# Banded attention with the sink as a score column and two pairs of heads in flight, and a router rewritten over both token blocks at once

**Profiler page.** The page is one execution under the profiler, slowest core; times in us unless marked ns, Lnnn a source line. Parts: engine busy times, 40 slices in busy tenths (PEclk is TensorE's granted clock), DMA queues, the critical chain, the costliest instruction groups (busy, mean ns, idle before and its releaser), DMA issues.

```text
span 1707.6 us, 29356 instructions
## 1 busy us (share of the span) xinstructions
PE 1635.0 (96%) x11462; PEld 1294.7 (76%) x11462; DVE 833.2 (49%) x1397; ACT 603.8 (35%) x1019; POOL 472.2 (28%) x257
## 2 busy tenths in 40 slices
PE   7999999999999999999999999998799999999996
PEld 6898999999998799899999988887744443434332
DVE  2664457788873463888885436766501011010102
ACT  2371453443542444534444334655211111111101
POOL 1331424555543142355555342221200000000000
PEclk9999999999999999999999999999899999999998
DMA  7464634555568453455535664232979999999995
GB/s 290 149 222 154 212 109 149 185 172 184 185 177 247 165 182 118 138 180 181 177 127 161 228 190 136 98 104 102 370 297 421 421 421 422 422 421 422 421 422 212
DMA packets 85773, 401.06 MB, mean 235 GB/s; under 512 B 9520, under 2 KB 14000, under 8 KB 60848
## 3 DMA queue, kind: packets, MB, share of 16 engines
q1 hardware_dynamic: 84672, 395.81, 62.9%
q10 hardware_dynamic: 1008, 3.96, 0.6%
HBM read 394.02 MB, written 1.05 MB: 231 GB/s over the span
## 4 chain that ended last, share of the span: by engine, by line
PE 40%; issue 31%; DVE 23%; ACT 4%; POOL 1%; DVEq 1%; DMA 0%; ACTq 0%; SPq 0%; POOLq 0%
DVE wl L1199 5%; DVE cf L1517 5%; PE pw L1957 5%; PE pw L1959 5%; PE pw L1958 5%; PE pw L2270 4%; DVE hid L1533 3%; ACT wh L699 3%; DVE cf L1520 3%; PE acc L1963 2%; PE acc L1957 2%; PE acc L1959 2%; PE acc L1958 2%; PE acc L2129 2%; DVE gpad L1511 1%
## 5 line engine op out<-in xcount | busy, mean ns | idle before, releaser
L1082 POOL TENSOR_TENSOR wl<-raw,wh 128x1024 fp32r<-128x1024 f32 x157 | 388.3, 2474 | 579.9 <-ACT wh L699 576.2
L699 ACT ACTIVATE wh<-raw 128x1024 fp32r<-128x1024 f32 x314 | 325.0, 1051 | 245.3 <-PE pw L1959 108.5
L1957 PE MATMUL pw<-ah,wh 128*128 128x256 f32 x1272 | 364.4, 287 | 7.5 <-DVE gt L1690 4.0
L1958 PE MATMUL pw<-ah,wl 128*128 128x256 f32 x1272 | 359.8, 283 | 0.0
L1959 PE MATMUL pw<-al,wh 128*128 128x256 f32 x1272 | 359.7, 283 | 0.0
L1199 DVE TENSOR_TENSOR wl<-raw,wh 128x1024 fp32r<-128x1024 f32 x157 | 202.2, 1288 | 126.0 <-ACT wh L699 125.6
L1957 PEld LDWEIGHTS pw<-ah,wh 128*128 128x128 f32 x1272 | 243.6, 192 | 12.8 <-issue 10.5
L1958 PEld LDWEIGHTS pw<-ah,wl 128*128 128x128 f32 x1272 | 243.9, 192 | 0.1
L1959 PEld LDWEIGHTS pw<-al,wh 128*128 128x128 f32 x1272 | 243.8, 192 | 0.0
L1957 PE MATMUL acc<-yh,wh 128*128 128x256 f32 x672 | 194.8, 290 | 6.9 <-DVE yl L1729 2.8
L1958 PE MATMUL acc<-yh,wl 128*128 128x256 f32 x672 | 191.3, 285 | 0.0
(11 more groups left out here) (315 smaller groups left out, 2601.8 us busy)
## 6 DMA issues: line engine op xcount, KB each, us to landing
raw<-in_stream SPq DMA_DIRECT2D x358, 512.0 KB, 3.3
raw<-in_experts SPq DMA_DIRECT2D x72, 1024.0 KB, 24.8
ring_w<-in_experts SPq DMA_DIRECT2D x47, 1024.0 KB, 26.7
ring_y<-in_experts SPq DMA_DIRECT2D x36, 1024.0 KB, 24.7
ring_m<-in_experts SPq DMA_DIRECT2D x24, 1024.0 KB, 24.8
ring_h<-in_experts SPq DMA_DIRECT2D x11, 1024.0 KB, 27.5
shifted<-hpad SPq DMA_DIRECT2D x16, 177.5 KB, 4.6
mem_t<-in_mem ACTq DMA_DIRECT2D x2, 1024.0 KB, 9.2
```

Of the source, the lines that this page charges most:

```text
L699: A.done(act.activation(wh[:, s.base % SPLIT, :], raw[:, slot_of(s.base), :], ACT.Copy), w_hi)
L1082: G.done(pool.tensor_tensor(wl[:, s.base % SPLIT, :], raw[:, slot_of(s.base), :], wh[:, s.base % SPLIT, :].bitcast(F32), ALU.subtract), w_ ...
L1957: pe.matmul(dst, wh[:, s.base % SPLIT, w], hi, start=start, stop=False, **kw)
L1958: pe.matmul(dst, wl[:, s.base % SPLIT, w], hi, start=False, stop=False, **kw)
```

**Timings so far.**

| what | before |
|---|---|
| time, median of 3 runs | 1708.94 us (1707.21 to 1710.25) |
| profiled execution, its own time | 1709.44 us |
| profiled execution, span | 1707.6 us |
| TensorE busy | 1635.0 us (96%) |
| VectorE busy | 833.2 us (49%) |
| ScalarE busy | 603.8 us (35%) |
| bytes moved by DMA | 401.06 MB, mean 235 GB/s |

**Task.**

```python
def banded_attention(q, k, v, slopes, max_back, unit, sinks=None):
    ...
    scores = jnp.where(valid, scores + bias, -jnp.inf)
    m = scores.max(axis=-1)
    if sinks is not None:
        m = jnp.maximum(m, sink)
    p = jnp.exp(scores - m[..., None])
    denom = p.sum(axis=-1)
    if sinks is not None:
        denom = denom + jnp.exp(sink - m)
    out = jnp.einsum('bsngrqk,bsnkgd->bsnqgrd', p, vv) / denom
    ...

def hier_moe(h, w_group, b_group, w_router, b_router, w_e_gate, w_e_up, w_e_down):
    g_logits = hf @ w_group + b_group
    g_w = softmax(g_logits)[argmax(g_logits)]
    e_logits = (hf @ w_router + b_router)[the 8 experts of that group]
    e_w, e_idx = lax.top_k(softmax(e_logits), 2); e_w = e_w / e_w.sum()
    for e in range(32):
        out = out + gates[:, e:e+1] * ((silu(hf @ w_e_gate[e]) * (hf @ w_e_up[e])) @ w_e_down[e])

def second_block(x, ...):
    h = rmsnorm(x, g_mix); proj = h @ w_in
    mixed = sigmoid(gate_d) * (y_dil @ w_br_dil) + sigmoid(gate_s) * (y_swa @ w_br_swa)
    x = x + mixed @ w_out
    x = x + hier_moe(rmsnorm(x, g_ffn), ...)
    return rmsnorm(x, g_final)
```

**Patch.** In the attention pairs with sinks the two sink values of each head stand as columns beside the score columns, at one of two places in the row, so one maximum and one exponential with its running sum take them in; the separate minimum, the additions and the exponential of the sinks are gone. The scores, masks, maxima and exponentials of pair `m + 1` are issued before pair `m - 1` is turned, with maxima, sums and reciprocals kept twice, and `mix2` is called within a branch slab, after three of its eight column blocks.

The router multiplies the gain into its weights and takes its products from the residual `x` chunk by chunk. The VectorE steps handle both token blocks in one instruction, the chosen experts are found without the gate values, which are worked out later, and the slot positions take two matmuls where there were five with the totals. The one-hot matrix is made ahead of three of the four low parts of the tokens; the gather takes all high parts and then all low parts, into other PSUM banks, and the experts' first products wait for each bank alone. Splits of some `wout` slabs stand earlier in the programs of ScalarE and VectorE.

The diff, cut to its core (long removed passages, which the listing above shows, are left out):

```diff
 
 FILLS = [[("win", n) for n in range(46 + 3 * m, 49 + 3 * m)] for m in range(4)]
 FILLS += [[("win", n) for n in range(58, 62)], [("brd", 0), ("brd", 1)], [("brd", 2), ("brd", 3)]]
-FILLS += [[("brs", n)] for n in range(6)] + [[("brs", 6), ("brs", 7)]]
-FILLS[NH], FILLS[NH + 1:] = FILLS[NH] + FILLS[NH + 1], []
+FILLS += [[("brs", 0), ("brs", 1)]] + [[("brs", n)] for n in range(2, 6)] + [[("brs", 6), ("brs", 7)]]
 
...
         def gather_bank(j):
 
-            return j if j < 4 else 3 - j % 2
+            return (acc[0], acc[3], acc[2], acc[1])[j] if j < 4 else pw[3 - j % 2]
...
             return pw[e] if m < 4 else pw[2 + e]
+
+        def sink_row(m):
+
+            return (3 * P + 2) * (m // 2 % 2)
+
+        def scored(m, e, qt):
+
+            if m < 4:
+                return sc[:, m % 2, e, :, keys_of(qt)]
+            return sc_rows[:, m % 2, e, sink_row(m) + (P + 1) * qt:sink_row(m) + (3 * P + 2 if qt else P + 1)]
+
+        def keys_at(m, e, g, lo, hi):
+
+            if m < 4:
+                return sc[:, m % 2, e, g, lo:hi]
+            return sc_rows[:, m % 2, e, sink_row(m) + 1 + lo:sink_row(m) + 1 + hi]
...
-                    s_ap, n = sc[:, m % 2, e, 0:groups(m), keys_of(qt)], 2 * qt + e
-                    A.done(act.activation(s_ap, s_ap, ACT.Exp, bias=nmax4[:, n:n + 1], accum_out=den4[:, n:n + 1]),
-                           S("a2_exp"))
+                    s_ap, n = scored(m, e, qt), 2 * qt + e
+                    A.done(act.activation(s_ap, s_ap, ACT.Exp, bias=nmax4[m % 2][:, n:n + 1],
+                                          accum_out=den4[m % 2][:, n:n + 1]), S("a2_exp"))
+
+            def sinks_set(m):
+
+                at = sink_row(m)
+                A.done(act.activation(sc_rows[:, m % 2, :, at:at + 3 * P + 2:3 * P + 1],
+                                      sink_pair(cols[:, C0["sinks"]:C0["sinks"] + 16], m).unsqueeze(2)
+                                      .broadcast_to([P, 2, TT]), ACT.Copy), S("a2_sink"))
+
+            def mixed_out2(m):
+
+                act.wait_ge(S("a2_mixed"), before(m + 1))
+                A.done(act.activation(yh[:, m, :], pw[2][:, 0:T], ACT.Copy), S("attn2_hi"))
...
-            for m in range(NH + 1):
+            for m in range(5):
                 ahead2(m, 0)
...
+                if m == 4:
...
+                    sinks_set(5)
+                    sinks_set(6)
+                    sinks_set(7)
+                    exps(5, 0)
+                    exps(5, 1)
...
+                    mixed_out2(m - 1)
+            for m in range(5, NH + 1):
+                turned_out2(m - 1, 0)
+                if m + 3 < NH:
+                    sinks_set(m + 3)
+                if m == NH:
+                    mixed_out2(m - 1)
+                ahead2(m, 0)
+                if m < NH:
+                    mixed_out2(m - 1)
+                if m + 1 < NH:
+                    exps(m + 1, 0)
+                    exps(m + 1, 1)
+                ahead2(m, 1)
             act.dma_start(rk[:], router_in).then_inc(S("router_in"), 16)
             for c in range(KC):
                 act.wait_ge(S("mixed"), c + 1)
                 A.done(act.activation(yh[:, c, :], gt[:, c, :], ACT.Copy, scale=0.5), S("mixed_hi"))
-            row_splits("wout")
+                if c in (2, 4, 6):
+                    split(At(S0["wout"] + c // 2 - 1 + AHEAD))
+            for n in range(3, 5):
+                split(At(S0["wout"] + n + AHEAD))
...
-                    act.wait_ge(S("group_max"), q + 1)
+                    act.wait_ge(S("group_max"), 1)
...
-                                      pw[gather_bank(j.base)][:, :].rearrange("p (k e s) -> p k e s", k=2, e=4),
+                                      gather_bank(j.base)[:, :].rearrange("p (k e s) -> p k e s", k=2, e=4),
...
                 kind = HEADS2[m][0]
                 dve.wait_ge(S("a2_scores"), before(m) + g + 1)
-                if m >= 2:
+                if 2 <= m < 6:
                     dve.wait_ge(S("a2_turned"), before(m - 1))
+                elif m >= 8:
+                    dve.wait_ge(S("a2_turned"), before(m - 3))
                 for e in range(2):
                     h = heads_of(m)[e]
                     slope = SLOPES_DIL[8 * g + h] if kind == "d" else SLOPES_SWA[h]
-                    V.done(dve.scalar_tensor_tensor(sc[:, m % 2, e, g, :], masks[:, g if kind == "d" else 3, :], -slope,
+                    V.done(dve.scalar_tensor_tensor(keys_at(m, e, g, 0, 3 * P), masks[:, g if kind == "d" else 3, :], -slope,
                                                     score_bank(m, g, e)[:, 0:3 * P], ALU.mult, ALU.add), S("a2_masked"))
 
...
-                    V.done(dve.tensor_reduce(n2, sc[:, m % 2, :, 0, keys_of(qt)], AX.X, ALU.max, negate=True))
-                    V.fence()
-                    V.done(dve.tensor_tensor(n2, n2, sink_pair(nsink, m), ALU.min), S("a2_max"))
+                    dve.wait_ge(S("a2_sink"), m - 3)
+                    at, end = sink_row(m) + (P + 1) * qt, sink_row(m) + (3 * P + 2 if qt else P + 1)
+                    V.done(dve.tensor_reduce(n2, sc_rows[:, m % 2, :, at:end], AX.X, ALU.max, negate=True), S("a2_max"))
...
+            def scores_taken(m):
+
+                masked(m, 0)
+                if m == 4:
+                    gate_out(m, 0)
+                row_max(m, 0)
+                row_max(m, 1)
+
+            def probabilities(m):
+
+                dve.wait_ge(S("a2_exp"), 4 * m + 4)
+                V.fence()
+                V.done(dve.reciprocal(rec4[m % 2], den4[m % 2]))
+                V.fence()
+                scaled(m, 0, 4)
...
-                    row_max(m, 0)
-                    row_max(m, 1)
+                row_max(m, 1)
+                if m:
+                    gate_out(m, 1)
+                for qt in range(TT):
+                    dve.wait_ge(S("a2_exp"), 4 * m + 2 * qt + 2)
+                    V.done(dve.reciprocal(rec4[m % 2][:, 2 * qt:2 * qt + 2], den4[m % 2][:, 2 * qt:2 * qt + 2]))
                     V.fence()
...
+            ahead2(4, 0)
+            scores_taken(4)
+            probabilities(4)
+            for n in (1, 2):
+                ahead2(4, n)
+                gate_out(4, n)
+            ahead2(4, 3)
+            scores_taken(5)
+            gate_out(4, 3)
+            mix_lo(3)
+            for m in range(5, NH):
+                if m == 7:
+                    dve.wait_ge(S("mix_gates"), 16)
+                    branch_out("brd", 0)
+                if m + 1 < NH:
+                    scores_taken(m + 1)
+                probabilities(m)
+                mix_lo(m - 1)
+                ahead2(m, 0)
+                ahead2(m, 1)
+            mix_lo(NH - 1)
+            ahead2(NH, 0)
...
                     mixed_low(c - 1)
+                if c == 1:
+                    ahead2(NH, 1)
+                if c in (3, 5, 7):
+                    split(At(S0["wout"] + c // 2 - 1 + AHEAD))
             mixed_low(KC - 1)
-            splits(S0["wout"], 8)
+            splits(S0["wout"] + 3, 2)
...
+            dve.wait_ge(S("router_in"), 16)
+            V.done(dve.tensor_tensor(rw, rw, cols[:, C0["g_ffn"]:C0["g_ffn"] + KC].unsqueeze(2)
+                                     .broadcast_to([P, KC, 36]), ALU.mult), S("router_gained"))
+            V.done(dve.memset(zeros[:].bitcast(F32), 0.0), S("zeros"))
...
-            V.fence()
-            for c in range(KC):
+            def h_chunk(c):
+                if c == 0:
+                    V.fence()
                 V.done(dve.tensor_scalar(hf[:, c, :], x[:, c, :], col("g_ffn", c), None, ALU.mult), S("h_ready"))
+
+            for c in range(KC - 1):
+                h_chunk(c)
             norm_parts("moe")
+            h_chunk(KC - 1)
             norm_mean("moe")
 
...
+            def wide(ap, n):
+                return ap.broadcast_to([P, TT, n])
+
+            def step(ins, sem=None):
+                V.done(ins, sem)
+                V.fence()
+
+            def first_of(dst, values, best, fresh, n):
+
+                step(dve.tensor_tensor(dst, values, wide(best, n), ALU.is_equal))
+                run = count[:, 0:TT * n]
+                step(dve.tensor_tensor_scan(run, fresh, dst.rearrange("p q n -> p (q n)"), 0.0, ALU.mult, ALU.add))
+                step(dve.scalar_tensor_tensor(dst, run.rearrange("p (q n) -> p q n", q=TT), 1.0, dst,
+                                              ALU.is_equal, ALU.mult))
...
             dve.wait_ge(S("router_full"), 1)
             dve.wait_ge(rstd_ready, NORMS["moe"] + 1)
             for q in range(TT):
                 V.done(dve.scalar_tensor_tensor(lg[:, q, :], acc[1][:, 64 * q:64 * q + 36], rcol[:, q:q + 1],
                                                 cols[:, C0["r_bias"]:C0["r_bias"] + 36], ALU.mult, ALU.add))
...
             V.fence()
-            V.done(dve.tensor_scalar(chosen[:], gates[:], 0.0, None, ALU.is_gt), S("chosen"))
-            V.done(dve.memset(zeros[:].bitcast(F32), 0.0), S("zeros"))
```

(170 more changed lines are left out.)

173 lines of the change are left out of this document (42 added, 131 removed).

**Predicted.** The prediction took the expert stage as bound by its weights' DMA, ending according to when TensorE begins emptying the ring. Attention 8 us plus router 10 us gave 18 us: 1708.9 - 18 = 1691 us, between 1684 and 1700.

**Outcome.** New time over old: 0.9875, so faster.

The changed kernel takes 1688.14 us (median of 4 runs, 1687.95 to 1688.30) where the kernel before takes 1709.31 us (median of 4, 1707.21 to 1710.25). The ratio is 0.9875, with a 95% interval of 0.9864 to 0.9887: 21.2 us faster.

The account below looks back on a forecast made before the run.

Parts of the forecast that it names:

- What paces the expert stage: Expert stage: its end moves with when TensorE begins emptying the ring; about 11 us of earlier expert work passed on whole.
- the slack that the prediction counted on: Just before the experts: the ring is full and DMA almost stands still, share 0.08 over 12.0 us.
- The router, 10 us predicted: End of output projection to experts, 29 us: earlier logits, quicker selection and gather together save 10 us, within the ring's slack.
- 2.5 predicted: Router logits: start about 2.5 us earlier, since the products no longer wait for the gained tokens.
- 4 predicted: Logits to chosen experts, 8.2 us: about 20 fenced steps at roughly 0.2 us make it 4.2, saving 4.
- 3.5 predicted: Router: fewer position matmuls, one-hot matrix ahead of low parts and earlier first products give about 3.5 us together.
- The attention, 8 us predicted: Sink pairs, TensorE busy 36.0 of 47.0 us: two pairs in flight remove most transpose waiting, 8 us of the 11.
- VectorE as the next limit: Stretch of the sink pairs: VectorE, busy 30.8 us there, becomes the next limit once most of the wait goes.
- The way to the other side: Router and attention: 0.4 us broadcast steps cancel the router gain, seven transposes each delayed 1 us; 1716 us; slower 0.03.

**Why the prediction was right, and which term was too small.**

**Main cause of the outcome.** The change starts the 32 experts 22.6 us earlier (first expert product at 1218.55 instead of 1241.16 us), 12.5 us of it by an earlier end of the attention and output projection and 10.1 us by a shorter router, and almost all of that reaches the end, since before the change DMA rested with a full ring of weights (share 0.08 from 1236 to 1248 us) until the experts had begun to empty it. The halves were run by themselves: the router part alone made the kernel 8.8 us faster, the attention part alone 13.1 us, together they gave 21.2 us.

**What paces the expert stage.** The prediction held that the end moves with the start of the experts, up to about 11 us of router time, the time for which DMA stood still. That was right. Shifts against the kernel before in us, of profiled executions except for the last column (the profiled execution was the slowest of its kernel for the attention part alone and for the fixed choice in the kernel before):

| kernel | end of projection | first expert product | span | median |
|---|---|---|---|---|
| fixed choice of experts, before | +2.0 | -3.1 | -3.4 | -5.7 |
| sink columns alone | -6.8 | -6.8 | -8.3 | -8.5 |
| router alone | +0.3 | -8.9 | -9.9 | -8.8 |
| attention part alone | -12.3 | -9.2 | -10.2 | -13.1 |
| the change | -12.5 | -22.6 | -21.1 | -21.2 |
| the change with a fixed choice | -12.5 | -26.1 | -21.2 | -21.4 |

The span follows the third column, to within 1.6 us, down to the change; in the last line it stops following. There the selection was replaced by a fixed table, the experts began 3.5 us earlier still, and nothing came of it. The time from the first expert product to the end says the same: 464.9 to 466.4 us in the kernel before and in each run in which DMA rested, 468.0 us in the changed kernel, 471.4 us in the changed kernel with the fixed choice. So the slack that the prediction counted on is used up, and 1.5 to 3 us of the change's own 22.6 were already lost in this way. What is left to set the end is the start of the transfers: after the one at 1175.3 us they go on at 1192.05 us (before at 1196.43) and then run without rest. No run moved that start alone, so this last point is argued and not shown.

**The router, 10 us predicted.** Right in sum and in its parts. The logits follow the end of the projection after 7.35 instead of 9.84 us (2.5 predicted, 2.5 measured). From the start of the logits to the end of the selection are 4.3 instead of 8.2 us (4 predicted, 3.9 measured), since fewer steps stand ahead of the choice: a fenced step on both token blocks costs 0.20 us, as much as a pair of steps on one block each did, but the reciprocals and products of the gates (2.7 us, from 1227.18 to 1229.90 us in the trace of before) now come after it, picking the group's logits takes two steps instead of four pairs, and each of the three searches for the first best value takes three steps instead of four pairs. From the selection to the first expert product are 7.4 instead of 11.1 us (3.5 predicted, 3.7 measured).

**The attention, 8 us predicted: this term was too small.** It measured 12.5 us at the end of the projection. The prediction took 8 us out of the 11 us for which TensorE was idle in the stretch of the sink pairs, and counted nothing else. TensorE's busy time from 1040 us to the end of the projection, in the kernel before and in the changed one, with the same number of matmuls, splits what was gained:

```profile
core 0: us, PE busy (x) PEld busy (x) DVE busy (x) ACT busy (x) POOL busy (x), PEclk, DMA share, GB/s
1040.00:1212.00 172.00, 156.01 (x1288) 139.00 (x1289) 115.76 (x246) 92.71 (x214) 41.92 (x17) 0.98 0.35 127
```

```profile
core 0: us, PE busy (x) PEld busy (x) DVE busy (x) ACT busy (x) POOL busy (x), PEclk, DMA share, GB/s
1040.00:1199.50 159.50, 153.52 (x1288) 136.06 (x1287) 115.92 (x209) 89.81 (x214) 41.12 (x17) 1.00 0.33 114
```

Idle time falls from 16.0 to 6.0 us, and the same matmuls take 2.5 us less. Of the 10.0 us of idleness 8.5 lie behind 1140 us (11.2 to 2.8 us), where the prediction looked: the 8 us were right for that. What it left out are 1.6 us of idleness ahead of that stretch and the 2.5 us that the matmuls took longer at the lower clock. Rows of the kernel before show that clock:

```profile
core 0: us, PE busy (x) PEld busy (x) DVE busy (x) ACT busy (x) POOL busy (x), PEclk, DMA share, GB/s
1140.00:1145.00 5.00, 1.94 (x18) 1.34 (x16) 4.83 (x13) 3.24 (x13) 2.35 (x1) 1.00 0.58 195
1145.00:1150.00 5.00, 5.00 (x31) 4.44 (x30) 2.92 (x12) 1.06 (x1) 0.00 (x0) 0.66 0.03 11
1150.00:1155.00 5.00, 5.00 (x46) 4.41 (x45) 3.81 (x9) 3.00 (x12) 0.00 (x0) 1.00 0.29 107
...
1185.00:1190.00 5.00, 3.98 (x21) 3.98 (x22) 3.81 (x10) 0.94 (x3) 0.00 (x0) 0.69 0.92 335
```

After a stretch in which TensorE was busy 1.94 of 5.00 us its clock is 0.66: 31 matmuls fit where 46 do in the next row, by which I estimate a loss of about 1.6 us (15 of 46 parts of 5.00 us; the shapes in the two rows are not quite the same). The clock falls again at 1185 us, after a wait of 2.8 us. In the changed kernel the first of those waits is gone, the second has shrunk to 0.5 us, and the clock is 1.00 from 1040 us to the end of the projection. In the kernel before the waits were thus paid twice, as idleness and as slow work behind it, and the prediction counted them once. In the sum 18 us were predicted: the attention gave 4.5 us more, the router 0.1 us more, and 1.5 us were lost at the end, which makes the 21.1 us by which the span is shorter.

**Which part of the attention change did it.** With the sink columns alone the kernel took 1701.32 us, 8.5 us less than before, and with the rest of the attention part (two pairs in flight, other fills and splits) 1696.43 us. The prediction named only the two pairs in flight. The columns take the minimum, two additions, an exponential and one more addition out of the chain that each pair's transposes wait for, and TensorE's waits on VectorE fell by 5.0 us with them. That the minimum met GpSimd's splits of weights into high and low parts, and took up to 1.56 instead of 0.16 us, was not the reason: with the minimum exchanged for a reduction, which took 0.16 us beside a split too, the kernel took 1709.08 us against 1710.98 us, a recorded ratio of 0.9994 (0.9984 to 1.0003). That leaves the removed steps, by elimination; how much each of them is worth by itself was not tried.

**VectorE as the next limit.** Right, in part: from 1100 us on TensorE still waits twice for scaled scores, 2.3 us in all, where it waited 5.1 us in four times before. VectorE is busy 26.2 of 35.0 us there, no more than three quarters (before 30.8 of 47.0 us). Behind the two waits stand two rounds of scaling, each 3.2 us long beside a GpSimd split and 1.0 us elsewhere (the last section).

**The way to the other side** that the prediction named, broadcast steps of 0.4 us and delayed transposes, did not come: the steps of the selection over 64 columns with a broadcast took 0.22 us, and TensorE's waits for scaled scores became fewer.

**What to carry to other kernels.**

Where a stage is bound by a stream of weights through a ring, look at whether the stream rests between filling the ring and the first use. Here, as long as it rested, nearly every microsecond by which the experts began earlier reached the end, and once it no longer rested, none did. Run a version with the work ahead of the stage taken out to learn on which side the kernel stands. Count a dip of TensorE's clock (here 2.5 us) beside the idle time that goes ahead of it, and count steps taken out of a chain between engines apart from a new order of the same steps. A long instruction in a trace, even one whose cause is plain, is no proof of a gain: a minimum that took 1.45 us beside a split and then 0.16 us gave nothing that could be measured.

**What the runs showed of the hardware.**

Some VectorE instructions wait for a GpSimd instruction that is under way, even where they have only 2 elements in each partition. In the kernel before, the minimum of two tiles with 2 elements in each partition took 0.16 us alone, but 1.45 us where a split of 2.39 us ran beside it, and ended with the split (at 1125.79 and 1125.77 us); as a reduction over one tile it took 0.16 us within a split. In the changed kernel four scalings of the scores took 3.15 us where a split of 2.45 us ran, and 1.01 us elsewhere (VectorE and GpSimd in order of time):

```profile
1150.61 2.45 POOL L1120 TENSOR_TENSOR wl<-raw,wh 128x1024 fp32r<-128x1024 f32 x1 [5.99 <-ACT wh L715]
...
1150.52 3.15 DVE L1764 TENSOR_SCALAR sc<-sc,small 128x128 f32<-128x128 f32 x4 [0.21 <-DVE small L1784]
...
1156.42 1.01 DVE L1764 TENSOR_SCALAR sc<-sc,small 128x128 f32<-128x128 f32 x4
```

TensorE's transposes waited 0.81 us for the scalings of the first row. The Trainium skill says, in "SBUF — State Buffer", section "Who interferes with whom", that VectorE and GpSimd share a pair of ports under an exclusive lock, that VectorE instructions with two inputs in SBUF, or of the single-source kind that runs on both read ports where its operands allow, contend for it with a GpSimd instruction that reads SBUF, and that reductions do not. The traces here agree in all three points, with the minimum at 1.45 us, the scalings at 3.15 us and the reduction at 0.16 us beside a split.

Until the ring's slack is used up, the clock that TensorE is granted in the router appears to reach the end. With the attention part alone the mean clock from the end of the projection to the first expert product was 0.63 in the profiled execution (0.76 in the same stretch of the kernel before), and these parts took 32.3 instead of 29.1 us. Its four executions lay 5.4 us apart: the two with a mean clock of 0.994 over the whole execution took 1693.77 and 1694.67 us, the two with 0.990 and 0.991 took 1699.15 and 1698.19 us. No run changed the clock by itself, so the link is argued. The four executions of the changed kernel, in which DMA does not rest, all had 0.996 and lay 0.35 us apart.
